# adaLN and Hyena-filter work spread through the layer-0 phases of a two-layer diffusion step

**Profile.** How to read it: one execution, slowest core, us unless ns; L and a number is a source line. 1 busy time by engine, 2 the same in 40 slices (tenths; PEclk the granted TensorE clock), 3 DMA queues, 4 the chain that set the end, 5 groups by cost and what they waited for, 6 DMA issues and landing times.

```text
span 3008.8 us, 27540 instructions; the slowest of 8 cores (2978.0 to 3008.8 us)
## 1 busy us (share of the span) xinstructions
PE 2047.7 (68%) x9222; PEld 886.7 (29%) x9394; DVE 1046.2 (35%) x1458; ACT 752.8 (25%) x1152; POOL 167.8 (6%) x183
## 2 busy tenths in 40 slices
PE   1162212166994146356776688786999999999997
PEld 0021101022442112112332233322444444444443
DVE  0133535531221114225556233333343333333333
ACT  0313535512010234311111555442011010011111
POOL 1000000000001000000000000000000000000000
PEclk9986656578997568557777899898999999999998
DMA  9612020037635631021220200116536536535541
GB/s 177 85 20 28 0 28 0 0 43 96 96 39 82 93 65 26 23 94 54 71 72 1 42 1 1 22 22 96 87 51 95 86 50 96 83 54 86 86 60 57
DMA packets 199177, 170.65 MB, mean 57 GB/s; under 512 B 14091, under 2 KB 184843, under 8 KB 199040
## 3 DMA queue, kind: packets, MB, share of 16 engines
q0 software_dynamic: 176128, 133.70, 31.9%
q1 hardware_dynamic: 22912, 35.18, 3.5%
HBM read 297.02 MB, written 5.54 MB: 101 GB/s over the span
## 4 chain that ended last, share of the span: by engine, by line
PE 60%; DVE 13%; DMA 10%; ACT 9%; issue 6%; POOL 1%; DVEq 0%; ACTq 0%; another core or an unknown queue 0%; SPq 0%; POOLq 0%
PE bank L148 60%; DMA ring<-l_w_mod 5%; DMA ring<-l_w_in 2%; DVE xc L567 1%; DVE cvh L806 1%; DVE rec L1023 1%; ACT h L429 1%; DVE Ys L927 1%; DVE sp L925 1%; DMA ring<-l_w_out 1%; DVE sp L924 1%; DVE a L615 1%; DVE sp L933 1%; DVE a L614 1%; DVE sp L932 1%
## 5 line engine op out<-in xcount | busy, mean ns | idle before, releaser
L148 PE MATMUL bank<-h,ring 128*128 128x512 bf16 (+1 forms) x4312 | 988.4, 389 | 201.0 <-DMA ring<-l_w_in 109.1
L148 PEld LDWEIGHTS bank<-h,ring 128*128 128x128 bf16 (+1 forms) x4400 | 436.8, 100 | 751.2 <-issue 262.6
L148 PE MATMUL bank<-actt,ring 128*128 128x512 bf16 x1726 | 379.7, 379 | 1.8
L670 ACT ACTIVATE sgt<-bank 128x512 f32<-128x512 f32 x220 | 131.3, 597 | 629.9 <-PE bank L148 629.9
L675 DVE TENSOR_TENSOR sgt<-sgt,bank 128x512 f32<-128x512 f32 x176 | 121.1, 688 | 363.1 <-PE bank L148 363.1
L148 PEld LDWEIGHTS bank<-actt,ring 128*128 128x128 bf16 x1760 | 172.3, 98 | 207.6
L688 DVE SCALAR_TENSOR_TENSOR x<-bank,mod,x 128x512 f32<-128x512 f32 x160 | 120.2, 751 | 253.8 <-PE bank L148 250.6
L148 PE MATMUL bank<-ymix,ring 128*128 128x512 bf16 x626 | 144.7, 391 | 62.5 <-DMA ring<-l_w_out 50.2
L148 PE MATMUL bank<-ring,Ys 128*128 128x512 bf16 x502 | 136.8, 425 | 62.2 <-DVE Ys L934 25.4
L148 PE MATMUL bank<-xcb,wa 128*128 128x512 bf16 x31 | 16.2, 621 | 220.4 <-ACT xcb L577 220.4
L148 PE MATMUL bank<-siluc,ring 128*128 128x1 bf16 x768 | 23.8, 165 | 162.8 <-DMA ring<-l_w_mod 162.8
(11 more groups left out here) (211 smaller groups left out, 1735.1 us busy)
## 6 DMA issues: line engine op xcount, KB each, us to landing
ring<-l_w_mod POOLq DMA_DIRECT2D x24, 1024.0 KB, 37.8
ring<-l_exp_down POOLq DMA_DIRECT2D x32, 704.0 KB, 7.2
ring<-iFm SPq DMA_DIRECT2D x16, 1024.0 KB, 7.7
ring<-l_exp_gate POOLq DMA_DIRECT2D x16, 1024.0 KB, 10.3
ring<-l_exp_up POOLq DMA_DIRECT2D x16, 1024.0 KB, 11.9
ring<-l_w_in POOLq DMA_DIRECT2D x11, 1024.0 KB, 15.8
ring<-l_w_out POOLq DMA_DIRECT2D x8, 768.0 KB, 15.3
ring<-l_exp_gate POOLq DMA_DIRECT2D x8, 768.0 KB, 7.1
```

Source lines behind the costliest of these rows:

```text
L148: ins = e.h.matmul(out_ap, lhsT, rhs, start=start, stop=stop)
L670: K.op(act, lambda h, hh=hh, sgt=sgt: h.activation(out=sgt.t[:], in_=bgk[hh].t[:], func=AF.Silu), r=(bgk[hh],), w=(sgt,))
```

**Timings so far.**

| | us |
|---|---|
| time, median of 2 runs (3002.67 to 3003.14) | 3002.9 |
| time of the profiled execution | 3009.84 |
| its span, slowest core (core 2) | 3008.8 |
| spans of the 8 cores | 2978.0 to 3008.8 |
| PE busy (matmul) | 2047.7 (68%) |
| DVE busy | 1046.2 (35%) |
| ACT busy | 752.8 (25%) |

**Reference program.**

```python
for layer in range(2):
    pm = silu(cond) @ w_mod + b_mod          # adaLN: six vectors of 1024 per layer
    h = rmsnorm(x, n1) * (1 + pm[1]) + pm[0]
    x = x + pm[2] * mixer(h)                 # layer 0: short conv | RG-LRU; layer 1: MLA | Hyena
    h = rmsnorm(x, n2) * (1 + pm[4]) + pm[3]
    x = x + pm[5] * ffn(h)                   # layer 0: SwiGLU; layer 1: top-2-of-8 experts
# the Hyena filter of layer 1 depends on weights and positions alone, not on x:
hid = sin(sin(z @ w1 + b1) @ w2 + b2)
k = (hid @ w3) * decay                       # forward and backward half, 512 channels each
k = k / sum(abs(k))
```

**Patch.** The adaLN of a layer becomes 12 tasks, one weight load and its 128 small matmuls' worth of columns each; the first four give the shift and scale of the first norm, and get a vector tile of their own. For layer 0 these four run ahead of the norm, and the other eight run two by two after each of the four steps of the conv phase. The Hyena filter becomes 13 tasks (two for each of the two sine layers, eight for the filter's chunks, one reciprocal); they and the 12 adaLN tasks of layer 1 run one by one after each of the 22 steps of the layer-0 feed-forward's gate and up part, and what is left after its last projection. A bank that collects over several tasks is reserved, and leaves the round of eight; ring slots that a phase still reads are held, and the ring skips them. The stages for adaLN 1 and for the filter in layer 1, with the filter's barrier, are gone. Some buffer counts change (hd 3 to 2, rt1 and rt2 2 to 1 in the MLA input phase, hbs 2 to 1, zs from two pairs to one pool of 7).

```diff
 def bank(self):
-    b = self.banks[self.bank_i]
-    self.bank_i = (self.bank_i + 1) % 8
+    while True:
+        b = self.banks[self.bank_i]
+        self.bank_i = (self.bank_i + 1) % 8
+        if b not in self.reserved:
+            return b
+def reserve(self):
+    b = self.bank()
+    self.reserved.append(b)
     return b
...
-def load(self, src3, k, n, q=None):
-    s = self.slots[self.i]
-    self.i = (self.i + 1) % len(self.slots)
+def load(self, src3, k, n, q=None, hold=False):
+    while True:
+        s = self.slots[self.i]
+        self.i = (self.i + 1) % len(self.slots)
+        if not getattr(s, "held", False):
+            break
+    s.held = hold
...
+def bg_step(n=1):
+    for _ in range(n):
+        if bg_tasks:
+            bg_tasks.pop(0)()
+def adaln_tasks(L, t):
+    def step(g):
+        if g == 0 or g == 4:
+            st["bank"] = K.reserve()
+        bank = st["bank"]
+        s_, v = ring.load(wview(wm, 0, 8, g * 512, 512), 8, 512)
+        for oc in range(4):
+            col = g * 4 + oc
+            for kc in range(8):
+                K.mm(bank, bank.t[:, col:col + 1], v[:, kc, oc * 128:(oc + 1) * 128], siluc.t[:, kc:kc + 1], ...)
+        if g == 3:      # moda = columns 0 to 15 + bias; gs1; release the bank
...
+        if g == 11:     # mod columns 16 to 47 + bias; gs2; release the bank
...
-mod0 = adaln(0, L0)
-gs1, gs2 = mod_vectors(0, mod0, L0)
+for tsk in tsk0[:4]:
+    tsk()
+bg_tasks.extend(tsk0[4:])
 norm_mod(...)
...
-pA = [ring.load(wview(w_in0, 0, 8, p * 512, 512), 8, 512) for p in range(3)]
+pA = [ring.load(wview(w_in0, 0, 8, p * 512, 512), 8, 512, hold=True) for p in range(3)]
 for j in range(4):          # conv phase
...
+    bg_step(2)
...
+def hy_filter_tasks(stack):   # the code of the filter stage, cut into tasks
+    def mlp_a(...):   # two matmuls, two ACT copies with bias
+    def mlp_b(...):   # six DVE operations and Sin on ACT
+    def hfil(pc):
+        if pc == 0:
+            st["sbank"] = K.reserve()
+        K.dma(sp, dec.t[:], dv[:, pc, :], dec, w=(dec,))
+        for part in range(2):
+            bk = K.bank()
+            K.mm(bk, bk.t[:], hid[1].t[:, pc * 128:(pc + 1) * 128], fw3.t[:, part * 512:(part + 1) * 512], ...)
+            # DVE: hft = bank * dec;  ACT: ymix = hft;  ACT: hfab = abs(hft)
+            K.mm(sbank, sbank.t[:], ones_bf.t[:], ab.t[:], ...)
+    def fin():        # rS = 1 / sbank; release
...
 def ffn_unit(...):
     for (c0, n) in ((0, 512), (512, 512), (1024, 384)):
-        sg_, vg = ring.load(..., 8, n)
-        su_, vu = ring.load(..., 8, n)
+        sg_, vg = ring.load(..., 8, n, hold=True)
+        su_, vu = ring.load(..., 8, n, hold=True)
         for jc in range(n // 128):
...
+            if jc == n // 128 - 1:
+                sg_.held = False
+                su_.held = False
+            bg_step()
...
+bg_tasks.extend(hy_filter_tasks(FF))
+bg_tasks.extend(adaln_tasks(1, ad1))
 for u in range(2):
     ffn_unit(W["l0_ffn_gate"], W["l0_ffn_up"], W["l0_ffn_down"], ...)
+bg_step(1000)
 K.barrier()
...
-mod1 = adaln(1, L1)
-gs1b, gs2b = mod_vectors(1, mod1, L1)
...
-(the filter stage of layer 1 and its barrier)
...
-hd_l = [rotbuf("hd", 3, [128, T], F32, MX) for _ in range(2)]
+hd_l = [rotbuf("hd", 2, [128, T], F32, MX) for _ in range(2)]
-hbs = rotbuf("hbs", 2, [128, 512], F32, P3)
+hbs = rotbuf("hbs", 1, [128, 512], F32, P3)
-zs = rotbuf(f"zs{q % 2}", 2, [128, 512], F32, P3)
+zs = rotbuf("zs", 7, [128, 512], F32, P3)
```

More of the change, by code:

```diff
@@ L66, in __init__ @@
         self.bank_i = 0
+        self.reserved = []
     def _eng(self, h, name, is_pe=False):
@@ L84, in bank, with release @@
     def bank(self):
-        b = self.banks[self.bank_i]
-        self.bank_i = (self.bank_i + 1) % 8
-        return b
+        while True:
[6 more added lines that the diff above has]
+        self.reserved.append(b)
+        return b
+    def release(self, b):
+        self.reserved.remove(b)
     def _need(self, r, w):
@@ L365, in rotbuf, with adaln_alloc @@
         return b
[L367 to L370, removed]
-        wm = W[f"l{L}_w_mod"]
[L372 to L376, removed]
+    bg_tasks = []
+    def bg_step(n=1):
+        for _ in range(n):
+            if bg_tasks:
+                bg_tasks.pop(0)()
+    def adaln_alloc(L, stack):
+        t = {}
+        t["bmod"] = small(f"bmod{L}", W[f"l{L}_b_mod"], [128, 48], stack=stack)
+        t["mod"] = K.sb(f"mod{L}", [128, 48], F32, stack)
+        t["moda"] = K.sb(f"moda{L}", [128, 16], F32, stack)
+        t["n1"] = small(f"n1_{L}", W[f"l{L}_norm1"], [128, 8], stack=stack)
+        t["n2"] = small(f"n2_{L}", W[f"l{L}_norm2"], [128, 8], stack=stack)
+        t["gs1"] = K.sb(f"gs1_{L}", [128, 8], F32, stack)
+        t["gs2"] = K.sb(f"gs2_{L}", [128, 8], F32, stack)
+        return t
+    def adaln_tasks(L, t):
+        wm = W[f"l{L}_w_mod"]
+        st = {}
+        mod, bmod = t["mod"], t["bmod"]
+        moda, modb = t["moda"], t["mod"]
+        def step(g):
[3 more added lines that the diff above has]
+            s_, v = ring.load(wview(wm, 0, 8, g * 512, 512), 8, 512)
             for oc in range(4):
@@ L380, in adaln @@
                     K.mm(bank, bank.t[:, col:col + 1], v[:, kc, oc * 128:(oc + 1) * 128], siluc.t[:, kc:kc + 1],
[L381 to L400, removed]
@@ new lines, in step @@
+                         r=(s_, siluc), start=(kc == 0), stop=(kc == 7),
+                         first=(col in (0, 16) and kc == 0), last=(col in (15, 47) and kc == 7))
+            if g == 3:
+                K.op(dve, lambda h: h.tensor_tensor(out=moda.t[:], in0=bank.t[:, 0:16], in1=bmod.t[:, 0:16], op=ALU.add),
+                     r=(bank, bmod), w=(moda,))
+                K.release(bank)
+                gs, n = t["gs1"], t["n1"]
+                K.op(dve, lambda h: h.tensor_tensor(out=gs.t[:], in0=moda.t[:, 8:16], in1=n.t[:], op=ALU.mult), r=(moda, n), w=(gs,))
+                K.op(dve, lambda h: h.tensor_tensor(out=gs.t[:], in0=gs.t[:], in1=n.t[:], op=ALU.add), r=(gs, n), w=(gs,))
@@ new lines, in step @@
+            if g == 11:
+                K.op(dve, lambda h: h.tensor_tensor(out=modb.t[:, 16:48], in0=bank.t[:, 16:48], in1=bmod.t[:, 16:48], op=ALU.add),
+                     r=(bank, bmod), w=(modb,))
+                K.release(bank)
+                gs, n = t["gs2"], t["n2"]
+                K.op(dve, lambda h: h.tensor_tensor(out=gs.t[:], in0=modb.t[:, 32:40], in1=n.t[:], op=ALU.mult), r=(modb, n), w=(gs,))
+                K.op(dve, lambda h: h.tensor_tensor(out=gs.t[:], in0=gs.t[:], in1=n.t[:], op=ALU.add), r=(gs, n), w=(gs,))
@@ L402, in norm_mod @@
+        return [(lambda g=g: step(g)) for g in range(12)]
     def norm_mod(gs_ap, sh_ap, rtiles, stack_unused=None, nfeat=D, out_fn=None, router=None):
@@ L461, in dbg_dump @@
             K.dma(sp, dbg_d[i], dt_.t[:], dt_, r=(dt_,))
+    ad1 = adaln_alloc(1, None)
+    rS = K.sb("rS", [128, 512], F32)
     L0 = contextlib.ExitStack()
-    mod0 = adaln(0, L0)
-    gs1, gs2 = mod_vectors(0, mod0, L0)
-    norm_mod(lambda c: gs1.t[:, c:c + 1], lambda c: mod0.t[:, c:c + 1], (gs1, mod0), L0)
+    ad0 = adaln_alloc(0, L0)
+    tsk0 = adaln_tasks(0, ad0)
+    for tsk in tsk0[:4]:
+        tsk()
+    bg_tasks.extend(tsk0[4:])
+    mod0, moda0, gs1, gs2 = ad0["mod"], ad0["moda"], ad0["gs1"], ad0["gs2"]
+    norm_mod(lambda c: gs1.t[:, c:c + 1], lambda c: moda0.t[:, c:c + 1], (gs1, moda0), L0)
     MX = contextlib.ExitStack()
@@ L533, in build @@
                  r=(bb[hh], cv), w=(ym[j],))
+        bg_step(2)
+    for p_ in pA:
+        p_[0].held = False
     K.barrier()
@@ L657, in build, with HFB, mlp_a, mlp_b @@
             dbg_dump(c, xs.t[:, c, :], (xh[c][0], xh[c][1]))
+    def HFB(part, pc):
+        return ym[part * 4 + pc // 2].t[:, (pc % 2) * 512:(pc % 2 + 1) * 512], ym[part * 4 + pc // 2]
+    def hy_filter_tasks(stack):
+        zin = small("zin", zin_d, [33, T], stack=stack)
+        fw1 = small("fw1", W["l1_hy_f_w1"], [33, 64], stack=stack)
+        fw2 = small("fw2", W["l1_hy_f_w2"], [64, 64], stack=stack)
+        fw3 = small("fw3", W["l1_hy_f_w3"], [64, 1024], stack=stack)
+        fb1 = small("fb1", W["l1_hy_f_b1"], [64, 1], stack=stack)
+        fb2 = small("fb2", W["l1_hy_f_b2"], [64, 1], stack=stack)
+        hid = [K.sb(f"hid{i}", [64, T], F32, stack) for i in range(2)]
+        ta = K.sb("sin_a", [64, T], F32, stack)
+        tb = K.sb("sin_b", [64, T], F32, stack)
+        ti = K.sb("sin_i", [64, T], I32, stack)
+        dv = decay_d.rearrange("(c p) n -> p c n", p=128)
+        st = {"nmm": 0}
+        tasks = []
+        for li, (wt, bt, src, kdim) in enumerate(((fw1, fb1, zin, 33), (fw2, fb2, hid[0], 64))):
+            def mlp_a(wt=wt, bt=bt, src=src, kdim=kdim):
+                for hh in range(2):
+                    bk = K.bank()
+                    K.mm(bk, bk.t[0:64, :], wt.t[0:kdim, :], src.t[0:kdim, HS[hh]], r=(wt, src), start=True, stop=True)
```

(62 more changed lines are left out.)

**Forecast.** Three stretches with TensorE nearly empty, 248 us, lay on the path that sets the end. Less 98 us returned in the feed-forward and 14 in the conv phase, 136 us come off 3003: 2867 us, likely 2828 to 2915.

**Effect.** Faster: a run takes 4.2% less time than it did.

| | before | after |
|---|---|---|
| time, median (us) | 3004.7 | 2878.27 |
| time of the profiled execution (us) | 3009.84 | 2875.32 |
| its span, slowest core (us) | 3008.8 (core 2) | 2874.3 (core 4) |
| spans of the 8 cores (us) | 2978.0 to 3008.8 | 2850.4 to 2874.3 |
| PE busy (us) | 2047.7 (68%) | 2033.3 (71%) |

PE is TensorE, DVE VectorE, ACT ScalarE. The median before is of all eight executions beside the changed kernel, so it differs a little from the 3002.9 us above. The ratio after to before is 0.9579, 95% interval 0.9568 to 0.9591: 126.5 us less, with the busy time of the engines almost the same.

What follows compares the result with a forecast made beforehand.

Steps and rivals of the forecast that it cites:

- 53 us off for eight layer-0 adaLN groups: Before the first norm: its matmuls start at 101.35, though the fourth weight group, all it needs, is multiplied by 47.8.
- 14 us of return in the conv phase: Conv phase: eight groups cost 8 us of PE, and one bank less for projections some 6 us more.
- The bank's part: Conv phase: one bank less for projections that use six per step costs some 6 us.
- 84 us off for the layer-1 adaLN: Layer-1 adaLN stage: takes 84 us with 11.9 us of PE work, bound by its loads; the change takes it away.
- 111 us off for the filter's stage: Layer-1 filter stage, 1219.38 to the next stage's load at 1330.70: 111 us that the change takes away.
- 98 us longer: Layer-0 feed-forward: chunks 68 us, sine layers about 4, adaLN tasks 12, bunched loads and lost clock 14.
- 68 us for the chunks' own time: Feed-forward: sixteen filter chunk halves at 3.6 to 5 us, with PE waiting for DVE and ACT; 58 to 80 us.
- The matmuls of the twelve adaLN groups: Feed-forward: twelve layer-1 adaLN tasks add 12 us of PE, 0.99 each.
- 14 us for bunched loads and lost clock: Feed-forward: allowance for loads that bunch in the second unit and some clock lost through the waits.
- The forecast's way to the other side: Feed-forward: waits drop its whole clock from 1.00 to 0.50, adding 224 us, near 3090; slower by over 2%: 0.01.
- The larger pool of spectral buffers: The larger zs pool: counted as nothing in the sum.
- The forecast's 136 us: Whole kernel: net gain, 248 us taken away less 98 in the feed-forward and 14 in the conv phase.

**Why the prediction was right, and where a term was too small.**

The forecast was 2867 us in a range of 2828 to 2915; measured were 2878.27 us, a ratio of 0.9579 (0.9568 to 0.9591) to the kernel before. The main cause of the gain is that three stretches in which TensorE had next to nothing to do, 250 us in all on core 2, left the path that sets the end, while the work in them moved to stages that run anyway. The stages gave back about half, most of it in the layer-0 feed-forward.

- The prediction took 53 us off for eight layer-0 adaLN groups moved behind the first norm. The norm starts 52.7 us earlier (48.69 against 101.35 us), and putting these groups back alone cost 48 us of the total.
- It allowed 14 us of return in the conv phase for these groups, 8 for their matmuls and 6 for the bank that is missing while they run. The phase takes 96.1 us with the groups, against 90.8 in the kernel before and 85.9 with the groups put back ahead of the norm: 5 to 10 us. The bank's part doesn't show: a later step of the phase takes 17.8 us with two groups in it and 16.1 without, and their matmuls are 1.7 us.
- It took 84 us off for the layer-1 adaLN. The stage was 85 us (935.15, the feed-forward's last addition, to 1020.08). Putting it back alone cost 62 us.
- It took 111 us off for the filter's stage; the lead grew by 112.7 us where the stage had been. But putting the filter back alone cost only 20 us, the smallest of the three, since 90.3 us had returned in the feed-forward.
- The step that was mis-sized is the feed-forward's "98 us longer". It grew by 112.4 us, from 231.9 (703.28 to 935.15) to 344.3 (662.45 to 1006.79). The 68 us for the chunks' own time were fair: a chunk, in which TensorE multiplies, waits for VectorE and ScalarE, and sums, holds TensorE for 7.4 us, the first one 11, 63 us in all. The matmuls of the twelve adaLN groups took 11 us where 12 were forecast. The term that was too small is the 14 us for bunched loads and lost clock; the trace shows 32. The matmuls behind the eight chunks took 20 us longer than at the full clock: steps of 9.1 to 9.7 us instead of 7.1, which began at half the full clock. Waits for loads took 8.5 us (5.82, 2.07 and 0.58), and the lower clock behind the first two of them 3 us. With the filter put back, so that the adaLN groups alone were in the feed-forward, it took 254.0 us, 22 us more than before: 11 us of matmuls, 8.7 us of waits for loads that came late behind the moved ones (7.28 and 1.46), and the rest mainly the lower clock behind the first of these.
- The forecast's way to the other side, the whole feed-forward at half clock, didn't come about, but its mechanism is real. In the stretch with six chunks the clock was 0.81. With only the chunk's two sum matmuls issued one task later, so that TensorE had other work while DVE and ACT ran, the clock over the chunks was 1.00, the feed-forward took 286.2 us, and the kernel 2827.5 us, 51 us under the changed kernel (58 us by ratio to the kernel before). TensorE's idle time in the feed-forward fell by 36 us, and its busy time, for the same matmuls, by 22 us. So the waits and the clock that falls behind them are shown as the reason why half of the filter's gain and more was lost.
- The larger pool of spectral buffers was counted as nothing. A round of the spectra takes 75.0 us in both traces (1419.40 to 1494.46 before, 1288.66 to 1363.67 after). The smaller buffer counts cost nothing that shows either: from the start of the LRU phase to the feed-forward it is 466.1 us after and 464.9 before, from the layer-1 norm to the last transposes 188.2 and 193.2.

With measured terms of core 2 the sum is 52.7 plus 85 plus 112.7, less 112.4 and 10.6 (the lead lost between the first norm and the LRU phase): 127 us. The forecast's 136 us come down to it by 14 us more cost in the feed-forward, 3 us less in the conv phase and 2 us more taken out of the path. That the sum comes within 1 us of the 126.5 measured is in part chance. Of the 10.6 us, 5.3 come from a load for which core 2 alone had waited less in the trace before (28.33 us, the other cores 31.5 to 33.6), and the 4.9 us gained ahead of the last transposes are not in the sum.

The profiled core 2 gained another 8 us behind the spectra, in stages that the change doesn't touch; attention ran at a clock of 0.97 there, 0.96 before. No run looked into this.

**What to carry to other kernels.**

An empty stretch of the busiest engine is worth its length less what its work costs where it is put, so price the new place by that stage's own limit, and count waits as well as work. When a task is slipped into a dense stream of an in-order engine, split it where it waits for another engine and issue the second half one task later: here that made the feed-forward 58 us shorter. Price loads that move into a stage by the DMA share with them in it (0.94 here, over nine of the groups), not by the mean of the stage before (0.50).

**What the runs showed of the hardware that had not been expected.**

Behind a chunk with two waits of 2.25 and 2.19 us, in which TensorE had 2.86 us of work in 7.3 us, the granted clock stood at 0.50 (1.2 GHz) for about 4 us of dense matmuls; the steps behind the other chunks are as long. The first matmuls after a load wait of 5.82 us ran at 0.50 too (9.22 us for a step). With the chunks' waits taken out and the same float32 matmuls left in, the clock over the chunks stayed at 1.00. The Trainium skill, page "TensorE: Matmul & The Clock Gate", section "A second HAM failure mode: psum-queue depth-cycling", tells of a kernel in which frequent short idle times between groups of matmuls made the clock swing between its two levels. These traces agree, with 0.81 as the mean over six chunks. The same page of the Trainium skill, section "HAM oscillation — how this bites in real kernels", tells of matmuls that start at the lower level after each wait for a load. The 9.22 us step agrees.
